# Order of ScalarE's and VectorE's splits at the heads of out_even and out_odd

### Which function is being tuned?

```python
def run_trunk(x, ...):
    for l in range(DEPTH):
        hn = rms_norm(x, p['norm_mix_pre'][l])
        mix, ... = even_mixer(hn, ...) if l % 2 == 0 else odd_mixer(hn, ...)
        x = x + rms_norm(mix, p['norm_mix_post'][l])
        hn = rms_norm(x, p['norm_ffn_pre'][l])
        x = x + rms_norm(swiglu(hn, p['w_ffn_in'][l], p['w_ffn_out'][l]), p['norm_ffn_post'][l])

def even_mixer(...):
    ...
    o = jnp.concatenate([o_a, o_b], axis=-1).astype(h.dtype)
    out = jnp.einsum('bte,ed->btd', o, p['w_out_even'][j])

def odd_mixer(...):
    ...
    o = jnp.concatenate([o_c, o_d], axis=-1).astype(h.dtype)
    out = jnp.einsum('bte,ed->btd', o, p['w_out_odd'][j])
```

### What was edited?

At the two heads ScalarE's order was w_hi of unit 0, w_hi of unit 1, x_hi of pairs 0 to 7. It becomes w_hi of unit 0, x_hi of pairs 0 to 3, w_hi of unit 1, x_hi of pairs 4 to 7. VectorE's order was w_lo of units 0 and 1, x_lo of pairs 0 to 7. It becomes x_lo of pairs 0 to 3, w_lo of unit 0, x_lo of pairs 4 and 5, w_lo of unit 1, x_lo of pairs 6 and 7. TensorE's and the queue's programs stay as they are.

```diff
-        def x_lo_dve(dve, src, fill):
+        def x_lo_dve(dve, g, src, fill):
             for c in range(8):
                 dve.wait_ge(sem("x_hi"), 8 * fill + c + 1)
                 dve.tensor_tensor(part(x_lo, c), src(c), part(x_hi, c).bitcast(f32), sub)\
                    .then_inc(sem("x_lo_mix"), 1)
+                if c in (3, 5):
+                    split_lo(dve, "dve", 0, g.unit0 + c // 5)
...
-        def mixer_x_act(act):
+        def mixer_x_act(act, g):
             for c in range(8):
+                if c in (0, 4):
+                    split_hi(act, 0, g.unit0 + c // 4)
                 act.activation(part(x_hi, c), mixer_part(c), ACT.Copy).then_inc(sem("x_hi"), 1)
...
-            act_head(act, plan["out_even"])
-            mixer_x_act(act)
+            mixer_x_act(act, plan["out_even"])
...
-            split_head(dve, "dve", plan["out_even"])
-            x_lo_dve(dve, mixer_part, FILL["mix0"])
+            x_lo_dve(dve, plan["out_even"], mixer_part, FILL["mix0"])
```

More of the change, by code:

```diff
@@ L1944, in _ @@
             act.wait_ge(sem("mix1_end"), 1)
-            act_head(act, plan["out_odd"])
-            mixer_x_act(act)
+            mixer_x_act(act, plan["out_odd"])
             act.wait_ge(sem("stored"), 16 * 3)
@@ L1979, in _ @@
             ret_dve(dve)
-            split_head(dve, "dve", plan["out_odd"])
-            x_lo_dve(dve, mixer_part, FILL["mix1"])
+            x_lo_dve(dve, plan["out_odd"], mixer_part, FILL["mix1"])
             evacuate(dve, plan["out_odd"], M, stats=2, skip=HEAD, after=plan["up10"])
```

### What did one profiled run look like?

The page is one execution under the profiler, slowest core; times in us unless marked ns, Lnnn a source line. Parts: engine busy times, 40 slices in busy tenths (PEclk is TensorE's granted clock), DMA queues, the critical chain, the costliest instruction groups (busy, mean ns, idle before and its releaser), DMA issues.

```text
span 3566.6 us, 61189 instructions
## 1 busy us (share of the span) xinstructions
PE 3352.9 (94%) x24672; PEld 3239.9 (91%) x24672; DVE 1917.7 (54%) x2317; ACT 1253.8 (35%) x1582; POOL 460.1 (13%) x400
## 2 busy tenths in 40 slices
PE   8998896858899999999999999998999999999997
PEld 8998885847889999999999899986989999999997
DVE  5446667584566454355544666924475543455444
ACT  5344343232353332233333435321453332233332
POOL 0018774000000000000000035920000000000000
PEclk9999997979899999999999999986999999999999
DMA  6443331000444454454444544533444444445543
GB/s 200 150 143 108 120 108 56 3 26 16 147 131 148 147 150 155 138 151 147 149 159 142 194 147 120 172 137 136 147 130 148 147 154 153 135 147 152 157 146 110
DMA packets 118662, 474.88 MB, mean 133 GB/s; under 512 B 13425, under 2 KB 15089, under 8 KB 115569
## 3 DMA queue, kind: packets, MB, share of 16 engines
q1 hardware_dynamic: 108864, 421.58, 38.4%
q10 hardware_dynamic: 9648, 51.17, 3.7%
HBM read 450.66 MB, written 22.03 MB: 133 GB/s over the span
## 4 chain that ended last, share of the span: by engine, by line
PE 88%; DVE 7%; ACT 2%; issue 1%; POOL 1%; DMA 0%; ACTq 0%; DVEq 0%; POOLq 0%
PE ps L348 49%; PE ps L352 25%; PE ps L1842 1%; PE ps L312 1%; PE ps L317 1%; PE ps L322 1%; PE ps L1862 1%; PE ps L1416 1%; PE ps L957 1%; PE ps L1418 1%; PE ps L1380 0%; PE ps L1365 0%; PE ps L935 0%; PE ps L1597 0%; DVE hEa L886 0%
## 5 line engine op out<-in xcount | busy, mean ns | idle before, releaser
L348 PE MATMUL ps<-x_hi,w_hi 128*128 128x320 f32 x4768 | 1424.1, 312 | 39.9 <-DVE x_lo L548 28.7
L288 ACT ACTIVATE w_hi<-raw 128x1024 fp32r<-128x1024 f32 (+1 forms) x756 | 842.0, 1114 | 1741.3 <-PE ps L352 1688.4
L348 PE MATMUL ps<-x_lo,w_hi 128*128 128x320 f32 x4768 | 1415.6, 310 | 0.0
L296 DVE TENSOR_TENSOR w_lo<-raw,w_hi 128x1024 fp32r<-128x1024 f32 (+1 forms) x640 | 834.5, 1306 | 788.3 <-ACT w_hi L288 775.7
L348 PEld LDWEIGHTS ps<-x_hi,w_hi 128*128 128x128 f32 x4768 | 902.1, 189 | 48.3 <-issue 30.7
L348 PEld LDWEIGHTS ps<-x_lo,w_hi 128*128 128x128 f32 x4768 | 902.1, 189 | 0.9
L352 PE MATMUL ps<-x_hi,w_lo 128*128 128x320 f32 x4768 | 800.9, 310 | 11.4 <-POOL w_lo L296 11.2
L352 PEld LDWEIGHTS ps<-x_hi,w_lo 128*128 128x128 f32 x4768 | 726.1, 189 | 15.2 <-POOL w_lo L296 14.3
L296 POOL TENSOR_TENSOR w_lo<-raw,w_hi 128x1024 fp32r<-128x1024 f32 x116 | 302.8, 2616 | 1682.2 <-ACT w_hi L288 1680.4
L348 PE MATMUL ps<-u_hi,w_hi 128*128 128x320 f32 x1408 | 416.6, 310 | 8.3 <-DVE u_lo L610 8.3
L348 PE MATMUL ps<-u_lo,w_hi 128*128 128x320 f32 x1408 | 416.1, 310 | 0.0
(11 more groups left out here) (374 smaller groups left out, 2902.9 us busy)
## 6 DMA issues: line engine op xcount, KB each, us to landing
raw<-in_w_ffn_in SPq DMA_DIRECT2D x352, 512.0 KB, 3.6
raw<-in_w_ffn_out SPq DMA_DIRECT2D x128, 704.0 KB, 4.1
raw<-in_w_in_even SPq DMA_DIRECT2D x116, 512.0 KB, 3.6
raw<-in_w_in_odd SPq DMA_DIRECT2D x96, 512.0 KB, 3.6
raw<-in_w_out_even SPq DMA_DIRECT2D x32, 512.0 KB, 3.6
raw<-in_w_out_odd SPq DMA_DIRECT2D x32, 512.0 KB, 3.6
hS<-in_state_hgrn ACTq DMA_DIRECT2D x4, 1024.0 KB, 4.9
out_hgrn_s<-hS ACTq DMA_DIRECT2D x4, 1024.0 KB, 5.1
```

The costliest lines, as they stand in the source:

```text
L288: nc.scalar.activation(w_hi[s % 2][:, 0:g.kt, :], raw[s % 4][:, 0:g.kt, :], ACT.Copy)\
L296: eng.tensor_tensor(w_lo[s % 2][:, 0:g.kt, :], raw[s % 4][:, 0:g.kt, :], w_hi[s % 2][:, 0:g.kt, :].bitcast(f32), sub).then_inc(sem(f"split ...
L348: nc.tensor.matmul(out, w_hi[s % 2][:, k, :], x[:, kk, :], start=half == 0 and k == 0 and x is xh, stop=False)
```

### What were the times without the change?

| what | value |
|---|---|
| time, median of 3 runs (lowest to highest) | 3572.96 us (3570.43 to 3578.23) |
| profiled execution | 3568.65 us, span 3566.6 us |
| granted TensorE clock, mean over the span | 0.957 |
| TensorE matmul busy | 3352.9 us (94%) |
| VectorE busy | 1917.7 us (54%) |
| ScalarE busy | 1253.8 us (35%) |
| one x_hi on ScalarE (L570), one x_lo on VectorE (L548), medians | 0.720 us, 0.820 us |
| idle of TensorE's L348 ended by x_lo of L548 | 28.7 us in 2 waits |

### Faster or slower?

The kernel needs nearly the same time, 0.29% less.

The changed kernel takes 3561.66 us (median of 7 executions), the kernel before 3573.35 us beside it: 11.7 us less by the medians, and outside the range given. The ratio of the two is put at 0.9971, 95% interval 0.996 to 0.9982. One execution of the kernel before, at 4055.29 us, is left out of that ratio. The profiled execution of the changed kernel has a span of 3558.6 us, 8.0 us less than before.

A forecast was written before the change was run, and what follows sets the result against it. TensorE, busy 94% of the span, was taken to bound the kernel. Gains of 1.0 us at out_even and 0.75 us at out_odd, 1.8 us in all (0.05%), gave 3571.2 us, range 3567.0 to 3576.0.

The forecast's parts named there:

- the change acts only at the heads of two products: Whole kernel: only the heads of out_even and out_odd change, where TensorE idles and then starts on the first x_lo.
- The earlier start: At both heads: first x_lo no longer waits behind both weight splits, so TensorE starts about 1.65 us earlier.
- The size at out_even: Head of out_even: a gain of 1.0 us counted, under a cap of 2.0 us.
- the half clock at the head: Head of out_even: if the clock rises at the same moment as before, 1.65 us earlier is worth only 0.85 us.
- the most that VectorE allows: Second unit at both heads: VectorE's last x_lo, about 0.7 us later, caps the gain at 2.0 and 0.75 us.
- The size at out_odd: Head of out_odd: a gain of 0.75 us, the cap set by VectorE's last x_lo.
- The way to a slower time: Both heads: raw buffers free later; reloads 4 us late at each would end near 3581 us; slower had chance 0.05.

### Why was the prediction wrong, and where it was right?

**The main cause.** The change moved the granted clock of TensorE in stages whose instructions it leaves alone. The largest is the last state products of retention, by which retention updates the state of its last head, just ahead of out_odd: 16.8 us at a granted clock of 0.50 before, 10.0 us at 0.94 after. Of the two levels, 0.50 is 1.2 GHz and 1.00 is 2.4 GHz; 0.94 is a mean, since the clock is at 1.00 from 1.2 us after their start. Sixteen added products that hold the clock up there, in the kernel before and with its old order, brought 9.6 us (ratio 0.997, interval 0.9958 to 0.9982), by their trace 7.2 us in the state products and 2.7 us behind out_odd. With the same products in the changed kernel too, only 1.7 us were left between the two, of the 11.7 us that the change had brought.

**The step that failed** was to take everything outside the two heads as unchanged ("the change acts only at the heads of two products") and to add up the heads alone, 1.8 us. The prediction looked at the clock inside the heads, but not at the stages ahead of and behind them, where TensorE also went between half and full clock. In the two traces the heads with the idle time ahead of them give 3.5 us, the last state products 6.7 us and the stages behind out_odd 2.7 us; 2.7 us are lost between out_even and those products. Together, before rounding, that is 10.1 us; the spans are only 8.0 us apart, as the start of the program, ahead of anything changed, was 2.1 us longer in the profiled execution of the changed kernel.

**The earlier start was right.** TensorE was to start 1.65 us earlier at each head, since the first x_lo no longer waits behind both weight splits. Its idle time ahead of the first product fell from 19.51 to 17.80 us at out_even. At out_odd ScalarE's first w_hi and TensorE's first product are 4.43 us apart before and 2.75 us after, 1.68 us less.

**The size at out_even was off.** The prediction counted 1.0 us, because the half clock at the head was expected to eat part of the earlier start, and gave 2.0 us as the most that VectorE allows. It was 2.16 us, a little over that too. The clock did not rise at the same moment as before: it rose 4.3 us after the first product instead of 5.7 us, so nothing of the earlier start was lost in the head. But 2.6 us were then lost again in two stages behind out_even, near 1023 us at a clock of 0.78 instead of 0.85 and near 1340 us at 0.91 instead of 1.00. A second trace of the changed kernel and two with the order changed at out_even alone have the same two losses within 0.15 us; with it changed at out_odd alone they are 0.1 us and nothing. So out_even's new order gains next to nothing by itself, and what it brought came from the state products.

**The size at out_odd was right.** The forecast was 0.75 us. With out_odd's order alone the way from the last state product to the third unit was 0.84 us shorter. In the changed kernel it was 1.31 us shorter; with out_even's order alone and the state products at 0.94 it was 0.48 us shorter without any change there, so the rest comes with the clock. With out_odd's order alone the median of the whole kernel was 3.5 us lower (ratio 0.9992, with an interval from 0.9983 to 1.0001 that takes in no change at all); in its trace two stages behind out_odd, more than 100 and 400 us later, got 1.1 and 1.5 us back from a higher clock. Both traces of the changed kernel have these two gains, and neither of the two with out_even's order alone has them.

**The way to a slower time did not come about.** The later release of the weight buffers was feared to make the reloads late. From the start of out_even's third unit the next 90 products, which take in the first reloaded weights, need 13.20 us in both traces.

**How far it is luck.** The clock's gain is not the same in every execution. The changed kernel had six of its seven executions between 3560.65 and 3564.11 us and one at 3570.45. With the order changed at out_even alone, one execution at 3576.28 us had the state products at 0.50 (17.0 us) and one at 3565.75 us at 0.94 (9.9 us); 3.6 us of the difference between the two lie in the start of the program. The kernel before had no execution below 3569.49 us in 24. So the order at out_even makes the high clock likely and does not ensure it.

The Trainium skill, page "TensorE: Matmul & The Clock Gate", section "What's actually happening", says that the number of products at the low clock differs from run to run of one kernel. The traces of the kernel with out_even's order alone agree, with 17.0 us against 9.9 us for the same products. The same page of the Trainium skill puts the cost of the ramp below 1% of a typical span. The one stage was worth 6.7 us of 3566.6 here, or 0.19%, which is within that and more than three times what the prediction had for the whole change.

**What stays open** is why the clock rises during the last state products in one trace and not in the other. The products ahead of them are the same. In the three traces in which it stayed at 0.50 the clock had last fallen 12.06 to 12.17 us ahead of the first state product; in the three in which it rose, 12.45 to 12.52 us ahead. So little parts the two outcomes in these six traces, but no run shows that it decides them. That a shift of out_even by itself, without the new order, does the same was not tried.

### What carries over to other kernels?

Where a profile shows stages at a granted clock below 1.00, a change upstream that moves them by a microsecond or two can move more time there than at its own place; follow the same products through both traces before the gain is put down to the edit. A stage that runs at half clock behind a row of small products is worth an experiment of its own: sixteen unused products that hold the clock up brought 9.6 us here. And compare several traces, for one execution may show either clock.

### What did the runs show of the hardware?

TensorE can be shown busy all the time and still be at half clock. In the kernel before, the second half of the last head's small products (128x8), with the products just ahead of and behind it, from 2444.0 to 2457.0, has 13.0 us busy of 13.0 us at a granted clock of 0.51. With sixteen unused 128x192 products between the small ones the stretch of 17.5 us around them runs at 1.00. The windows rows (stretch, length, busy time of each engine with TensorE's first, granted clock, DMA share, GB/s), without the added products, then with them:

```profile
2444.00:2457.00 13.00, 13.00 (x49) 11.28 (x49) 1.94 (x4) 1.23 (x3) 0.00 (x0) 0.51 0.13 53
```

```profile
2446.50:2464.00 17.50, 17.50 (x114) 14.95 (x114) 8.72 (x9) 0.18 (x1) 0.00 (x0) 1.00 0.29 121
```

Added work can cost nothing where it raises the clock: the sixteen added products left the way from out_even's third unit to the state products 0.5 us shorter than without them (1536.87 against 1537.37 us).

Outside the heads and the stages at half clock the two traces agree closely: 1800 rows of products that start at 1075.3 us before (1076.3 after) take 264.39 and 264.40 us, and 3900 that start at 1356.8 us (1359.4) take 575.18 and 575.19 us.
